# Mixed rows rounded in two token parts, first tiles in the order of free banks, six resident weights rounded by ScalarE

## Chip, cores and metric

One core of a Trainium2 chip runs the whole program. The metric is the device time of one execution in microseconds (us), the median of several runs, lower is better. On this core TensorE multiplies matrices into PSUM (8 banks, called 0 to 7 here), VectorE, ScalarE and GpSimd work elementwise (GpSimd is POOL in the profile, VectorE DVE, ScalarE ACT), and SyncE (SP) issues loads. Each engine runs its own list of instructions in order and waits for the others by semaphores.

## The reference

Two blocks follow each other: one of dilated attention and a state space mixer, and one of two hybrid layers on 1024 tokens and 256 context tokens. The change touches only the end of each hybrid layer:

```python
def hybrid_layer(x, xc, ..., w_in, ..., w_out, ln_g, ln_b, need_ctx):
    ...                                   # projections h @ w_in and three branches
    y = jnp.concatenate([y_conv, y_ret, y_na], axis=-1) @ w_out
    x_new = layer_norm(DEEPNORM_ALPHA * x + gate[:, None] * y, ln_g, ln_b)
    if not need_ctx:
        return x_new, None
    ...                                   # the same for the 256 context tokens
```

Layer 0 needs the context rows (1280 tokens, `TT`), layer 1 does not (1024 tokens, `S`). The mixed rows are the concatenated `y`, 1024 channels in 8 blocks of 128 (`k` = 0 to 7: 0 and 1 the convolution, 2 to 4 the retention, 5 to 7 the neighbourhood attention).

## The kernel before

All float32 products are made of three passes on rounded parts: each factor is split into a rounded part `hi` and the rest `lo`, and `hi*hi + lo*hi + hi*lo` is summed in PSUM (`PASSES`, `res_mul`).

**The mixer** (`mix_pe`, `mix_act`, `mix_dve`). TensorE computes the projections part by part (L1441) into banks 0 and 1 and places the steps of retention and attention between them at counts written out by hand. In the last segment (group `j` = 6, the convolution, beside attention heads `hp` = 2) the last slot `q` = 7 has the parts of tokens 0 to 511, 512 to 1023 and, in layer 0, 1024 to 1279. ScalarE empties a part (L1646 for slot 7). The last attention outputs are multiplied out of PSUM by VectorE (`evacuate`, L1988), after that the last step of the convolution, "times z" (L1943), writes channel block 1.

**The mixed rows.** `mixed_act` (L2321) rounds `Y2[:, k]` into `act_hi[:, k]` over all tokens of the layer in one cast for each k, in the order `CONV_LAST` = 2, 3, 4, 5, 6, 7, 0, 1. It starts when the last projection is done (`slot_used`), because `act_hi` also holds the input of the projections. `mixed_dve` (L2329) subtracts and writes `act_lo`. VectorE does the first two (`EARLY_Y` = 2) ahead of "times z" and the other six after its stage mark.

**The weights of `w_out`.** SyncE loads a weight block of 128x1024 into one of two buffers `w_raw` by parity (L2366), after the block two before it has been split (`slot_split`). `keep` on GpSimd splits slots 0 and 1 into the usual `w_hi`, `w_lo` (L2476, L2479; slot 1's buffer comes free with the last projection), waits until TensorE, ScalarE and VectorE have all passed the stage mark (`stage_done`), and then, for slots 2 to 7, writes `hi` (L2604) and `lo` (L2606) to six resident places `RES_L` in the room of the mixer's tensors.

**The product and the norm.** `res_first` runs over the 8 channel blocks and, in each, over token tiles 0 to 3, tile t in banks 2t and 2t+1: 6 matmuls of 512 columns for each tile and block, 24 a block (L407). A tile is done with the last block (i = 7), tile 0 after 7 blocks and 6 matmuls, 174 in all. Then follow tiles 4 to 9 (layer 0) or 4 to 7 one after the other. `ln_dve` takes a tile: times gate (L2200), plus residual row x (L2204), statistics, norm (L2221). `ln_act` first loads gate, gain and bias rows and two rows of x (L2137, L2138, L2139, L2116), in layer 0 the next layer's modulation ahead of them (L2300), squares (L2121), stores a tile (L2129) and loads the next x (L2116). ScalarE comes to these loads when all `y_lo` are there.

Of the kernel before, what the change touches and what calls it, by code (L numbers as in the profile page):

```python
# [133 lines left out]
def build(nc, io, out):  # L134
    x_in = io["x"].rearrange("b s d -> (b s) d")
    ctx = ExitStack()
    with ctx:
# [272 lines left out]
                        ins.then_inc(slot_used, 1)  # L410
            return ins

        def res_first(pe, slot0, res, split=None, order=IN_ORDER):

            for i, k in enumerate(order):
                if split is not None:
                    pe.wait_ge(y_lo, split + i + 1)
                pe.wait_ge(slot_split, slot0 + i + 3)
                for t in range(4):
                    ins = res_mul(pe, res, i, k, t, 2 * t, used=(i >= 2 and t == 3))  # L420
                    if i == KT - 1:
                        ins.then_inc(r_mul, 1)
# [868 lines left out]
        def inner_parts(l, j, i):  # L1291
# [2 lines left out]
            slots = sum(4 if b < 6 else 8 for a in range(2) for b in range(N_GROUPS) if (a, b) < (l, j)) + PARTS[l][j][i][0]  # L1294
            return HALVES_DONE + n - slots

        def n_mms(l, j):
            return 24 * len(PARTS[l][j])

# [318 lines left out]
        def mix_act(act, l):  # L1618
# [116 lines left out]
            def nat_segment(hp):  # L1735
                j = hp + 4
                b0, u0, h0, marks = block_base(l, hp), head_base(l, hp), half_base(l, hp), nat_marks(l, hp)
                logs = LOG2 if hp < 2 else LOG2_LAST

                def probs(n, h):  # L1740
                    log, st = logs[n % 2][h], STAT2[:, n % 2, h]
                    w = 64 * window_of(n)[1]
                    act.wait_ge(u_negmax, u0 + (2 * n + h + 1) - U_DONE)
                    if w > 0:
                        C.activation(log[:, 0:w], log[:, 0:w], ACT.Exp, bias=st[:, 4:5],  # L1745
                                     accum_out=st[:, 0:1]).then_inc(u_probs, 1)
                    C.activation(log[:, 640:N_LOG], psum[:, 3 + 2 * h, 64:64 + CTX], ACT.Exp, bias=st[:, 4:5],
                                 accum_out=st[:, 1:2]).then_inc(u_probs, 1)

                def take_pt(n, h):  # L1750
                    act.wait_ge(u_turned, u0 + (2 * n + h + 1))
                    act.wait_ge(u_out, b0 + n)
                    c0 = 0 if n < GRID_BLOCKS else 640
                    C.copy(PT2[h][:, c0:N_LOG], flat(6, 2)[:, c0:N_LOG]).then_inc(u_pt, 1)  # L1754

                if hp == 0:
                    slow = dict(allow_slow_non_contiguous=True)
                    act.wait_ge(r_done, 3 * l + 3)
                    act.dma_start(NMASK[:, :], io["c_nmask"]).then_inc(n_mask, 16)
                    for k in range(3):  # L1760
                        act.dma_start(CW[:, :, k], io["conv_w_2"][l, k].rearrange("(c p) -> p c", p=P), **slow).then_inc(v_const, 16)
                    act.dma_start(CW[:, :, 3], io["conv_b_2"][l].rearrange("(c p) -> p c", p=P), **slow).then_inc(v_const, 16)
                    load_bias(1)
                if hp == 1:
                    act.wait_ge(u_evac, b0)
                    load_bias(2)
                evacs(j, 0, NAT_A)
                act.wait_ge(v_turned, VT_DONE + 6 * l + 2 * hp + 2)
                C.copy(VR2[:, 8:10].rearrange("p a c -> p (a c)"), psum[:, 4, 0:2 * P]).then_inc(v_rows[0], 1)
                evacs(j, NAT_A, NAT_B)  # L1770
                probs(0, 0)
                probs(0, 1)
                at = NAT_B
                for n in range(NB[l]):
                    for h in range(2):
                        x = marks[2 * n + h]
                        evacs(j, at, x)
                        at = x
                        take_pt(n, h)
                        if n + 1 < NB[l]:  # L1780
                            probs(n + 1, h)
                evacs(j, at, n_mms(l, j))

            act.dma_start(CON[:, :], io["c_ret"]).then_inc(p_const, 16)
# [275 lines left out]
        def ln_rows(tok, con):  # L2060
            return lambda t: tok[t * P:(t + 1) * P, :] if t < NT else con[(t - NT) * P:(t - NT + 1) * P, :]

        def ln_pe(pe, l):

            base, n0 = F_DONE + 10 * l, T_DONE + 10

            def tile(t, last=False):
                if l == 0:
                    pe.wait_ge(f_scaled, base + (t - 3 if t < 6 else t - 1))
                    res_tile(pe, RES_L, t, 2 * (t % 2), last, CONV_LAST)  # L2070
                else:
                    pe.wait_ge(f_scaled, base + t - 3)
                    res_tile(pe, RES_L, t, 2 * (t % 4), last, CONV_LAST)

            def turn(t):
                n = n0 + t
                if t < 2:
                    pe.wait_ge(f_scaled, base + t + 3)
                else:
                    pe.wait_ge(t_full_act, n - 1)  # L2080
                    pe.wait_ge(t_full_dve, n - 1)
                pe.wait_ge(f_sum, base + t + 1)
                turn_row(pe, n, L_N[:, t % 4])

            res_first(pe, SLOT_L3[l] + 32, RES_L, Y_DONE + KT * l, CONV_LAST)
            if l == 0:
                tile(4)
                turn(0)
                turn(1)
                tile(5)  # L2090
                turn(2)
                turn(3)
                tile(6)
                turn(4)
                tile(7)
                turn(5)
                tile(8)
                turn(6)
                tile(9, True)
                turn(7)  # L2100
                pe.wait_ge(f_scaled, base + 9)
                mix_pe(pe, 1, 0)
                turn(8)
                turn(9)
            else:
                tile(4)
                tile(5)
                tile(6)
                tile(7, True)
# [171 lines left out]
        LNX = (ln_rows(x2, io["ctx_2"][0]), ln_rows(x3, xc3))  # L2281
        LNO = (ln_rows(x3, xc3), ln_rows(out.rearrange("b s d -> (b s) d"), None))

        EARLY_Y = 2

        def hybrid_pe(pe, l):
            mix_pe(pe, l)
            stage_mark(pe)
# [18 lines left out]
                nc.vector.tensor_scalar(gain[:, 0], gain[:, 0], 1.0, None, ALU.add).then_inc(t_gain, 1)  # L2307
            dve.wait_ge(t_gain, 2 * (l + 1))

        def mixed_act(act, l):  # L2310

            act.wait_ge(slot_used, SLOT_L3[l] + 32 + 2)
            cols = (TT, S)[l]
            for k in CONV_LAST:
                if k == 2:
                    act.wait_ge(r_done, 3 * l + 3)
                if k == 5:
                    act.wait_ge(u_evac, block_base(l, 2) + NB[l])
                if k < 2:
                    act.wait_ge(v_chain, V_CHAIN * l + V_CHAIN // 2 * (k + 1))  # L2320
                nc.scalar.copy(act_hi[:, k, 0:cols], Y2[:, k, 0:cols]).then_inc(y_hi, 1)  # L2321

        def mixed_dve(dve, l, i0, i1):

            cols = (TT, S)[l]
            for i in range(i0, i1):
                k = CONV_LAST[i]
                dve.wait_ge(y_hi, Y_DONE + KT * l + i + 1)
                nc.vector.tensor_tensor(act_lo[:, k, 0:cols], Y2[:, k, 0:cols], act_hi[:, k, 0:cols].bitcast(F32),  # L2329
                                        ALU.subtract).then_inc(y_lo, 1)  # L2330

        def hybrid_act(act, l):
            act.wait_ge(n_padded, 16 * 7 * (l + 1))
            mix_act(act, l)
            stage_mark(act)
            mixed_act(act, l)
            act.wait_ge(y_lo, Y_DONE + KT * (l + 1))
            act.wait_ge(stage_done, 3 * (7 + 2 * l))
            if l == 0:
                load_gains(act, 1)  # L2340
            ln_act(act, l, LNX[l], LNO[l])
            if l == 0:
                stage_mark(act)
            else:
                stage_end(act, 10)

        def hybrid_dve(dve, l):
            mix_dve(dve, l)
            stage_mark(dve)
            mixed_dve(dve, l, EARLY_Y, KT)  # L2350
            if l == 0:
                add_gains(dve, 1)
            ln_dve(dve, l)
            if l == 0:
                stage_mark(dve)
            else:
                stage_end(dve, 10)
# [106 lines left out]
        def _(pool):  # L2464
# [124 lines left out]
            def keep(slot0, res, stage):  # L2589
# [8 lines left out]
                for k in range(2, KT):  # L2598
                    n = slot0 + k
                    hi, lo = res[k - 2]  # L2600
                    if stage == 2 and k >= 5:
                        pool.wait_ge(y_lo, 2 * (k - 4))
                    pool.wait_ge(slot_loaded[k % 2], 16 * (n // 2) + 16)
                    G.tensor_tensor(hi[:, :], w_raw[:, k % 2], one[:, 0:1].to_broadcast([P, 1024]), ALU.mult).then_inc(slot_hi, 1)  # L2604
                    pool.wait_ge(slot_hi, n + 1)
                    G.tensor_tensor(lo[:, :], w_raw[:, k % 2], hi[:, :].bitcast(F32), ALU.subtract).then_inc(slot_split, 1)  # L2606

# [1049 lines left out]
```

## Time and profile before

| | us |
|---|---|
| median of 3 runs | 3405.25 (3405.14 to 3410.74) |
| the profiled execution | 3414.51 |
| its span, first to last instruction | 3412.9 |
| TensorE busy | 3259.5 (96%) |
| VectorE busy | 1400.0 (41%) |
| ScalarE busy | 1239.5 (36%) |
| GpSimd busy | 828.9 (24%) |
| share of TensorE in the chain that ended last | 85% |

The mean granted TensorE clock is 0.981 of full speed. A busy share says what an engine does over the whole span and not what limits a stretch of it, so the rows below are read by stretch. The end of the mixer of layer 0 lies at about 2571 us, that of layer 1 at about 3296 us of the span.

### The profile page before, as it was taken

What the parts mean: (1) busy time and instruction counts of PE and PEld (TensorE: products, weight loads), DVE (VectorE), ACT (ScalarE), POOL (GpSimd) and SP (SyncE); (2) the same over time, 40 slices, a digit from 0 to 9 for tenths busy, and PEclk for the clock granted to TensorE, in tenths of its full rate; (3) what the DMA queues carried; (4) which work ended last, traced back from release to release, by engine and by line L of the source; (5) the groups of instructions that cost most, each with busy time, mean ns of one, the idle gap of its engine ahead of it and who ended that gap; (6) DMA issues with size and microseconds to landing.
All of it is one profiled execution on the core that took longest, in us unless ns stands there. A gap on an engine that the chain in (4) does not pass through costs nothing.

```text
span 3412.9 us, 49149 instructions
## 1 busy us (share of the span) xinstructions
PE 3259.5 (96%) x19726; PEld 2603.1 (76%) x19726; DVE 1400.0 (41%) x3290; ACT 1239.5 (36%) x2573; POOL 828.9 (24%) x419
## 2 busy tenths in 40 slices
PE   5999999999999998999999899999999999999997
PEld 4777777788887877778878777777887777777775
DVE  3233131321213125489233344454545724455554
ACT  4444434344433434321322322255332423244431
POOL 1145445211111131223332211100224111111240
PEclk9999999999999998999999999999999999999998
DMA  5313233244533233223624200011003310111113
GB/s 137 73 41 83 57 83 79 57 120 117 139 93 107 78 107 109 77 78 109 212 80 142 72 26 26 26 37 30 26 26 111 118 47 25 32 37 36 32 51 122
DMA packets 324519, 261.01 MB, mean 76 GB/s; under 512 B 75269, under 2 KB 288537, under 8 KB 324298
## 3 DMA queue, kind: packets, MB, share of 16 engines
q10 hardware_dynamic: 122156, 143.83, 14.2%
q1 hardware_dynamic: 202142, 114.09, 12.0%
q8 instruction: 157, 2.57, 0.3%
q14 instruction: 64, 0.52, 0.0%
HBM read 220.89 MB, written 48.58 MB: 79 GB/s over the span
## 4 chain that ended last, share of the span: by engine, by line
PE 85%; DVE 5%; DMA 4%; ACT 2%; SPq 1%; issue 1%; POOL 1%; ACTq 1%; DVEq 0%
PE psum L2651 24%; PE psum L1441 24%; PE psum L407 11%; PE psum L329 5%; PE psum L1553 2%; PE psum L2664 2%; PE psum L1573 2%; PE psum L2708 2%; PE psum L1562 2%; PE psum L2690 2%; DMA arena<-x 1%; DMA arena<-weight_rows 1%; PE psum L1478 1%; PE psum L2853 1%; SPq L2410 1%
## 5 line engine op out<-in xcount | busy, mean ns | idle before, releaser
L2485 POOL TENSOR_TENSOR w_lo<-w_raw,w_hi 128x1024 fp32r<-128x1024 f32 x122 | 294.8, 2416 | 1607.2 <-ACT w_hi L2948 825.8
L1441 PE MATMUL psum<-act_hi,w_hi 128*128 128x512 f32 (+1 forms) x1376 | 514.3, 374 | 10.8 <-DVE act_lo L469 5.9
L2651 PE MATMUL psum<-act_hi,w_hi 128*128 128x512 f32 x1280 | 506.4, 396 | 10.4 <-ACTq L2912 5.8
L2651 PE MATMUL psum<-act_lo,w_hi 128*128 128x512 f32 x1280 | 508.8, 397 | 0.0
L1441 PE MATMUL psum<-act_lo,w_hi 128*128 128x512 f32 (+1 forms) x1376 | 507.9, 369 | 0.0
L1441 PE MATMUL psum<-act_hi,w_lo 128*128 128x512 f32 (+1 forms) x1376 | 506.4, 368 | 0.0
L2651 PE MATMUL psum<-act_hi,w_lo 128*128 128x512 f32 x1280 | 505.0, 395 | 0.0
L3408 DVE CUSTOM_DVE_ANT_0 arena<-psum,arena 128x128 f32<-128x128 f32 (+1 forms) x384 | 112.0, 347 | 490.9 <-PE psum L2690 335.4
L1441 PEld LDWEIGHTS psum<-act_hi,w_hi 128*128 128x128 f32 x1376 | 260.5, 189 | 65.6 <-issue 16.3
L1441 PEld LDWEIGHTS psum<-act_hi,w_lo 128*128 128x128 f32 x1376 | 260.2, 189 | 47.3 <-issue 7.0
L1441 PEld LDWEIGHTS psum<-act_lo,w_hi 128*128 128x128 f32 x1376 | 260.8, 190 | 45.2 <-issue 9.0
L2651 PEld LDWEIGHTS psum<-act_hi,w_hi 128*128 128x128 f32 x1280 | 241.8, 189 | 67.9 <-issue 10.9
L2651 PEld LDWEIGHTS psum<-act_lo,w_hi 128*128 128x128 f32 x1280 | 241.8, 189 | 60.7 <-issue 12.1
L2651 PEld LDWEIGHTS psum<-act_hi,w_lo 128*128 128x128 f32 x1280 | 241.7, 189 | 55.2 <-issue 5.9
L2476 POOL TENSOR_TENSOR w_hi<-w_raw,one 128x1024 fp32r<-128x1024 f32 x48 | 95.3, 1984 | 698.9 <-PE psum L1441 294.7
L1169 ACT ACTIVATE arena<-psum 128x512 f32<-128x512 f32 x144 | 133.0, 925 | 184.8 <-PE psum L2651 141.1
L2957 ACT ACTIVATE arena<-arena 128x128 f32<-128x128 f32 (+1 forms) x384 | 168.5, 441 | 75.3 <-DVE arena L3408 74.7
L3005 ACT COPY arena<-psum 128x1024 f32<-128x1024 f32 (+1 forms) x96 | 83.7, 872 | 280.1 <-PE psum L2708 225.4
L1754 ACT COPY arena<-psum 128x896 f32<-128x896 f32 (+1 forms) x108 | 91.5, 847 | 164.5 <-PE psum L1573 118.2
L2479 POOL TENSOR_TENSOR w_lo<-w_raw,w_hi 128x1024 fp32r<-128x1024 f32 x48 | 123.3, 2568 | 3.8
L1745 ACT ACTIVATE arena<-arena 128x512 f32<-128x512 f32 (+1 forms) x96 | 72.3, 753 | 123.5 <-DVE arena L1970 123.5
L329 PE MATMUL psum<-w_hi,act_hi 128*128 128x512 f32 x256 | 100.8, 394 | 5.9 <-DVE act_lo L469 3.5
(372 smaller groups left out, 5493.4 us busy)
## 6 DMA issues: line engine op xcount, KB each, us to landing
w_raw<-in_attn_w_in SPq DMA_DIRECT2D x80, 512.0 KB, 3.8
w_raw<-in_w_in SPq DMA_DIRECT2D x64, 512.0 KB, 4.0
spare<-in_w_mod ACTq DMA_DIRECT2D x24, 1024.0 KB, 8.1
x<-arena ACTq DMA_DIRECT2D x24, 512.0 KB, 2.9
arena<-x ACTq DMA_DIRECT2D x24, 512.0 KB, 4.8
arena<-in_x ACTq DMA_DIRECT2D x16, 512.0 KB, 5.3
arena<-weight_rows ACTq DMA_DIRECT2D x16, 512.0 KB, 6.8
w_raw<-in_ssm_w_in SPq DMA_DIRECT2D x16, 512.0 KB, 3.8
```

Source lines behind the costliest of these rows:

```text
L329: ins = nc.tensor.matmul(psum[:, t, :], a[:, k, t * P:(t + 1) * P], w[:, par, i * 512:(i + 1) * 512], start=(k == 0 and a is act_hi and w ...
L407: ins = nc.tensor.matmul(psum[:, bank + c, :], a[:, k, t * P:(t + 1) * P], w[:, c * 512:(c + 1) * 512], start=(i == 0 and w is hi and a is ...
L1169: return nc.scalar.activation(dst, src, ACT.Copy, scale=SCALE if p % 3 == 0 else 1.0)
L1441: ins = nc.tensor.matmul(psum[:, n % 2, 0:c], w[:, slot % 2, k * P:(k + 1) * P], a[:, k, c0:c0 + c], start=(m == 0), stop=(m == 23))
L1754: C.copy(PT2[h][:, c0:N_LOG], flat(6, 2)[:, c0:N_LOG]).then_inc(u_pt, 1)
L2476: G.tensor_tensor(w_hi[:, par], w_raw[:, par], one[:, 0:1].to_broadcast([P, 1024]), ALU.mult).then_inc(slot_hi, 1)
L2479: G.tensor_tensor(w_lo[:, par], w_raw[:, par], w_hi[:, par].bitcast(F32), ALU.subtract).then_inc(slot_split, 1)
L2485: G.tensor_tensor(w_lo[:, par], w_raw[:, par], w_hi[:, par].bitcast(F32), ALU.subtract).then_inc(slot_split, 1)
L2651: ins = nc.tensor.matmul(psum[:, h % 2, :], w[:, (3 + j) % 2, k * P:(k + 1) * P], a[:, k, c:c + 512], start=(m == 0), stop=(m == 23))
L2957: nc.scalar.activation(lg, lg, ACT.Exp, scale=-1.0, bias=st[:, 2 + h, u:u + 1], accum_out=st[:, h, u:u + 1]).then_inc(u_probs, 1)
L3005: nc.scalar.copy(PT.rearrange("p a (h c) -> p a h c", h=2)[:, :, :, 0:c], psum[:, 4:6, :].rearrange("p a (h c) -> p a h c", h=2)[:, :, :, ...
L3408: nc.vector.tensor_tensor_reduce(LOG[:, a, h * 256:h * 256 + P * nk], psum[:, 2 + h, 256 * a:256 * a + P * nk], BIAS[:, h, bias_cols(g, u) ...
```

## The change

1. The mixed rows are rounded and subtracted in two token parts: first tokens 0 to 511 of all 8 channel blocks, then the rest (512 to 1279, or to 1023 in layer 1): 16 casts and 16 subtractions a layer in place of 8 and 8. `EARLY_Y` becomes 3. The first three casts are issued inside the mixer, once tokens 0 to 511 of the last slot are projected (`half_done`), ahead of ScalarE's emptying of the remaining parts. VectorE subtracts three ahead of "times z".
2. `res_first` takes the tiles of a block in the order 2, 3, 1, 0 (the last block in the order 0 to 3). For its first block it waits for each tile's banks separately (`banks_free`).
3. For slots 2 to 7 ScalarE writes `hi` by a copy (`round_rows`), with two casts of the second token part between one slot and the next. GpSimd keeps only the `lo`. ScalarE comes to its loads of the norm after the last of these and all `y_lo`.

```diff
-        def res_first(pe, slot0, res, split=None, order=IN_ORDER):
+        def res_first(pe, slot0, res, split=None, order=IN_ORDER, free=None):
...
                 pe.wait_ge(slot_split, slot0 + i + 3)
-                for t in range(4):
+                for t in range(4) if free is None or i == KT - 1 else (2, 3, 1, 0):
+                    if free is not None and i == 0:
+                        free(t)
...
+                if hp == 2:
+                    x = max(at, 24 * (LAST_SLOT[l] + 1))
+                    evacs(j, at, x)
+                    at = x
+                    mixed_act(act, l, 0, EARLY_Y)
                 evacs(j, at, n_mms(l, j))
...
+        def banks_free(pe, l):
+
+            def free(t):
+
+                if t == 2:
+                    pe.wait_ge(u_probs, half_base(l, 2) + halves_before(2 * NB[l]))
+                if t == 3:
+                    pe.wait_ge(u_pt, head_base(l, 2) + 2 * NB[l])
+                if t == 1:
+                    pe.wait_ge(u_evac, block_base(l, 2) + NB[l])
+                if t == 0:
+                    for b in range(2):
+                        pe.wait_ge(g_evac[b], EVACS_DONE + parts_before(l, N_GROUPS) // 2)
+            return free
...
-            res_first(pe, SLOT_L3[l] + 32, RES_L, Y_DONE + KT * l, CONV_LAST)
+            res_first(pe, SLOT_L3[l] + 32, RES_L, Y_DONE + 2 * KT * l, CONV_LAST, banks_free(pe, l))
+            pe.wait_ge(y_lo, Y_DONE + 2 * KT * (l + 1))
...
+        def mixed_cols(l, i):
+
+            return CONV_LAST[i % KT], slice(0, 512) if i < KT else slice(512, (TT, S)[l])
+
+        def round_rows(act, n, hi):
+
+            act.wait_ge(slot_loaded[n % 2], 16 * (n // 2 + 1))
+            act.wait_ge(slot_hi, n)
+            nc.scalar.copy(hi[:, :], w_raw[:, n % 2]).then_inc(slot_hi, 1)
+
+        def mixed_act(act, l, i0, i1):
+
+            for i in range(i0, i1):
+                k, cols = mixed_cols(l, i)
+                if i == 0:
+                    act.wait_ge(half_done, inner_parts(l, 6, LAST_SLOT[l]) + 1)
                     act.wait_ge(r_done, 3 * l + 3)
-                if k == 5:
+                if i == EARLY_Y:
+                    act.wait_ge(slot_used, SLOT_L3[l] + 32 + 2)
                     act.wait_ge(u_evac, block_base(l, 2) + NB[l])
-                if k < 2:
+                if i < KT and k < 2:
                     act.wait_ge(v_chain, V_CHAIN * l + V_CHAIN // 2 * (k + 1))
-                nc.scalar.copy(act_hi[:, k, 0:cols], Y2[:, k, 0:cols]).then_inc(y_hi, 1)
+                nc.scalar.copy(act_hi[:, k, cols], Y2[:, k, cols]).then_inc(y_hi, 1)
...
-            mixed_act(act, l)
-            act.wait_ge(y_lo, Y_DONE + KT * (l + 1))
+            mixed_act(act, l, EARLY_Y, KT)
             act.wait_ge(stage_done, 3 * (7 + 2 * l))
+            for k in range(2, KT):
+                round_rows(act, SLOT_L3[l] + 32 + k, RES_L[k - 2][0])
+                if k < 6:
+                    mixed_act(act, l, KT + 2 * k - 4, KT + 2 * k - 2)
+            act.wait_ge(y_lo, Y_DONE + 2 * KT * (l + 1))
...
-            mixed_dve(dve, l, EARLY_Y, KT)
+            mixed_dve(dve, l, EARLY_Y, 2 * KT)
...
-                    G.tensor_tensor(hi[:, :], w_raw[:, k % 2], one[:, 0:1].to_broadcast([P, 1024]), ALU.mult).then_inc(slot_hi, 1)
+                    if stage < 7:
+                        G.tensor_tensor(hi[:, :], w_raw[:, k % 2], one[:, 0:1].to_broadcast([P, 1024]), ALU.mult).then_inc(slot_hi, 1)
                     pool.wait_ge(slot_hi, n + 1)
```

## Rows read from the trace of the kernel before

**Rows 1.** Chain that ended last, in order of time (start us, us, what), layer 0.
```profile
2604.62 7.31 DMA w_raw<-in_w_out
...
2618.29 1.23 DVE arena L2200
...
2627.98 3.96 DMA arena<-x
```

**Rows 2.** The same view, end of layer 1's mixer.
```profile
3299.31 43.34 PE psum L407 x174
```

**Rows 3.** Timeline of TensorE (start, us, what, count, idle before and releaser), layer 0.
```profile
2574.95 1.22 PE L407 MATMUL psum<-w_hi,act_hi 128*128 128x512 f32 x2 [3.44 <-DVE act_lo L2329]
...
2578.38 0.63 PE L407 MATMUL psum<-w_hi,act_lo 128*128 128x512 f32 x2
2578.84 0.62 PE L407 MATMUL psum<-w_lo,act_hi 128*128 128x512 f32 x2
...
2599.16 0.70 PE L407 MATMUL psum<-res_l_hi,act_hi 128*128 128x512 f32 x2 [0.30 <-POOL res_l_lo L2606]
```

**Rows 4.** The same view, layer 1.
```profile
3299.31 1.22 PE L407 MATMUL psum<-w_hi,act_hi 128*128 128x512 f32 x2 [3.17 <-DVE act_lo L2329]
...
3305.36 0.62 PE L407 MATMUL psum<-w_hi,act_lo 128*128 128x512 f32 x2
```

**Rows 5.** Busy time in two windows; after POOL: PEclk (granted clock), DMA share, GB/s.
```profile
2574.90:2578.40 3.50, 3.45 (x9) 2.73 (x10) 3.50 (x1) 3.50 (x4) 2.24 (x1) 0.53 0.03 4
3299.00:3305.30 6.30, 5.99 (x14) 4.74 (x15) 6.15 (x4) 5.71 (x6) 3.94 (x2) 0.51 0.27 83
```

**Rows 6.** Timeline of VectorE in narrow windows, layer 0.
```profile
2570.65 0.29 DVE L1988 TENSOR_TENSOR arena<-psum,arena 128x128 f32<-128x128 f32 x1 [9.03 <-PE psum L1573]
...
2573.39 1.51 DVE L2329 TENSOR_TENSOR act_lo<-arena,act_hi 128x1280 fp32r<-128x1280 f32 x1 [2.45 <-ACT act_hi L2321]
...
2578.41 1.55 DVE L1943 TENSOR_TENSOR arena<-arena 128x1024 f32<-128x1024 f32 x2
...
2583.26 3.69 DVE L2329 TENSOR_TENSOR act_lo<-arena,act_hi 128x1280 fp32r<-128x1280 f32 x1
```

**Rows 7.** The same view, layer 1.
```profile
3294.65 0.29 DVE L1988 TENSOR_TENSOR arena<-psum,arena 128x128 f32<-128x128 f32 x1 [9.23 <-issue]
...
3298.01 1.24 DVE L2329 TENSOR_TENSOR act_lo<-arena,act_hi 128x1024 fp32r<-128x1024 f32 x1 [3.07 <-ACT act_hi L2321]
```

**Rows 8.** Timeline of GpSimd, layer 0.
```profile
2571.65 1.89 POOL L2476 TENSOR_TENSOR w_hi<-w_raw,one 128x1024 fp32r<-128x1024 f32 x1 [10.65 <-PE psum L1441]
2573.62 3.51 POOL L2479 TENSOR_TENSOR w_lo<-w_raw,w_hi 128x1024 fp32r<-128x1024 f32 x1
...
2602.20 2.40 POOL L2606 TENSOR_TENSOR res_l_lo<-w_raw,res_l_hi 128x1024 fp32r<-128x1024 f32 x1
```

**Rows 9.** Timeline of ScalarE, both layers (ACTq rows are issues of loads).
```profile
2571.54 0.38 ACT L1646 ACTIVATE arena<-psum 128x256 f32<-128x256 f32 x1 [3.04 <-PE psum L1441]
...
2600.40 3.27 ACTq L2300 DMA_DIRECT2D arena<-mod_rows  x4
...
2606.05 1.30 ACTq L2116 DMA_DIRECT2D arena<-x  x2
...
3322.56 0.82 ACTq L2137 DMA_DIRECT2D arena<-mod_rows  x2
...
3324.60 2.09 ACTq L2116 DMA_DIRECT2D arena<-x  x2
```

**Rows 10.** Groups, 3296.5 to 3305 (busy us, mean ns); issues 2560 to 2625 (to landing).
```profile
L2321 ACT CAST act_hi<-arena 128x1024 fp32r<-128x1024 f32 x8 | 7.8, 1041 | 0.3 <-issue 0.2
...
w_raw<-in_w_out SPq DMA_DIRECT2D x6, 512.0 KB, 3.5
```

**Rows 11.** Landing of the x loads (L2116), 2590 to 2660, then 3320 to 3350.
```profile
DMA to landing us min/median/max: 4.0/5.6/10.7
...
DMA to landing us min/median/max: 10.8/10.8/10.8
```

More of the change, by code:

```diff
@@ L1295, in inner_parts @@
             return HALVES_DONE + n - slots
+        EARLY_Y = 3
+        LAST_SLOT = [PARTS[l][6].index((7, 0, 512, False)) for l in range(2)]
         def n_mms(l, j):
@@ L2282, in build @@
         LNO = (ln_rows(x3, xc3), ln_rows(out.rearrange("b s d -> (b s) d"), None))
-        EARLY_Y = 2
         def hybrid_pe(pe, l):
@@ L2308, in add_gains @@
             dve.wait_ge(t_gain, 2 * (l + 1))
[L2310 to L2315, printed above, removed]
+        def mixed_cols(l, i):
[9 more added lines that the diff above has]
+                    act.wait_ge(half_done, inner_parts(l, 6, LAST_SLOT[l]) + 1)
                     act.wait_ge(r_done, 3 * l + 3)
-                if k == 5:
+                if i == EARLY_Y:
+                    act.wait_ge(slot_used, SLOT_L3[l] + 32 + 2)
                     act.wait_ge(u_evac, block_base(l, 2) + NB[l])
-                if k < 2:
+                if i < KT and k < 2:
                     act.wait_ge(v_chain, V_CHAIN * l + V_CHAIN // 2 * (k + 1))
-                nc.scalar.copy(act_hi[:, k, 0:cols], Y2[:, k, 0:cols]).then_inc(y_hi, 1)
+                nc.scalar.copy(act_hi[:, k, cols], Y2[:, k, cols]).then_inc(y_hi, 1)
         def mixed_dve(dve, l, i0, i1):
-            cols = (TT, S)[l]
             for i in range(i0, i1):
-                k = CONV_LAST[i]
-                dve.wait_ge(y_hi, Y_DONE + KT * l + i + 1)
-                nc.vector.tensor_tensor(act_lo[:, k, 0:cols], Y2[:, k, 0:cols], act_hi[:, k, 0:cols].bitcast(F32),
+                k, cols = mixed_cols(l, i)
+                dve.wait_ge(y_hi, Y_DONE + 2 * KT * l + i + 1)
+                nc.vector.tensor_tensor(act_lo[:, k, cols], Y2[:, k, cols], act_hi[:, k, cols].bitcast(F32),
                                         ALU.subtract).then_inc(y_lo, 1)
```

## The prediction

> **What bounds the kernel now.** TensorE is busy nearly all the time, so the question is where it waits or runs slowly, and what a shift there is worth. I read the chain of work that ended last over the ends of the two mixers, then TensorE's timeline there, then the timelines of the engines it waits for. Three things show.
>
> First, between the last projection and the first tile TensorE sits idle for 3.44 us in layer 0 and 3.17 us in layer 1, each time for VectorE's first `act_lo` [rows 3, 4]. That subtraction comes late because ScalarE starts its casts only after it has emptied the last part, at 2571.92 [rows 9], and VectorE needs 1.51 us for 1280 columns (1.24 for 1024) [rows 6, 7].
>
> Second, the granted clock after the gap is 0.53 and 0.51, the lower level of 1.2 GHz [rows 5]. In layer 0 the matmuls from 2574.95 to 2578.38 are 8, in layer 1 those from 3299.31 to 3305.36 are 14 [rows 3 to 5]. At full clock two matmuls take 0.46 us (2578.38 to 2578.84) [rows 3]. So the slow stretch cost 3.43 - 1.84 = 1.6 us in layer 0, and 6.05 - 3.2 = 2.85 us in layer 1.
>
> Third, GpSimd is nearly as late as TensorE in layer 0. The chain runs over its splits and over the last weight load of 7.31 us [rows 1]. From the first tile's start to VectorE's L2200 are 2618.29 - 2574.95 = 43.3 us, less 1.6 for the clock 41.7. Layer 1's 174 matmuls took 43.34 - 2.85 = 40.5 [rows 2]. The difference of 1.2 us are TensorE's two waits for a `lo` (idle 0.30 each, with the restart around them; one is shown) [rows 3]. Layer 1 has none: its chain is matmuls alone up to L2200 [rows 2].
>
> Behind the first L2200 both layers go on as a chain of VectorE and loads of x (3.96 us for one) [rows 1]. TensorE's later tiles hang on that chain or run beside it, so what the first L2200 wins reaches the end, if nothing else is late.
>
> **A law that I use.** VectorE's two-input operations and GpSimd's operations take turns. 1280 columns take 1.51 us alone and 3.69 beside GpSimd; a `lo` takes 2.40 alone and 3.51 beside VectorE, a `hi` 1.89 [rows 6, 8]. The 3.69 is 1.4 of its own and the other's 2.3. I take it that each waits for the other's running operation. The Trainium skill says so in "SBUF — State Buffer", section "SBUF: two separate sides": an exclusive lock, held for the full instruction. That speaks against this change: it cuts 8 subtractions into 16, and each piece can wait for a whole GpSimd operation. By that rule each of the 8 more pieces can cost a wait, and VectorE's list could grow. By the rows a wait is at most 2.4 us, so 8 more would be 19 us in a layer; but there can't be more waits than GpSimd operations beside them, and those fall from 14 to 8 (slot 1's two and six `lo`). I count the waits one by one below.
>
> **Part 1, early casts.** A cast of 512 columns is half of 1.04 us and some fixed time, 0.6 at most [rows 10]. ScalarE idles 3.04 us before its last emptying in layer 0 [rows 9], so three casts (1.8 us) hide there; without that cover they would delay the emptying, and banks 0 and 1 with it, by 1.8. VectorE is still held by the last attention output, which ends at 2570.94 and 3294.94 [rows 6, 7]. Its first piece of 512 columns costs 0.70 (1.24 - 512 columns at 1.05 ns, the slope between 1.51 and 1.24). So `act_lo` is there at 2571.65, against a last projection that ended at 2574.95 - 3.44 = 2571.51: idle 0.2 with the semaphore, gain **3.2**. In layer 1 it is there at 3295.65, before the projection's end at 3299.31 - 3.17 = 3296.14: idle 0.1, gain **3.1**. After a gap this short I expect no slow clock: gain **1.6 and 2.85**. Bounds for that: none of it, or all.
>
> **Part 2, order of tiles.** Banks 4 to 7 and 2, 3 are free by 2570.94, banks 0, 1 at 2571.92 in layer 0; tile 0 is now fourth, 4 us later. The waits cost nothing. Had the order stayed, TensorE would wait some 0.3 us in layer 0 and 0.6 in layer 1 for the emptying of bank 0 or 1.
>
> **Part 3, what is late next.** Slot 1 can't be split before the last projection: GpSimd starts at 2571.65 and was done at 2577.13 [rows 8]. TensorE's first block takes 24 matmuls at 0.23 = 5.5 us, so it needs slot 1 at 2577.2. VectorE now stands in GpSimd's way earlier. By the law: piece 2 to 2572.3, `hi` to 2574.1, piece 3 to 2574.7, `lo` to 2577.0. That just holds. In layer 1 the `hi` waits for a piece (0.5) and the `lo` for "times z" (1.2, since that one no longer comes behind long subtractions): done at about 3302.2 against a need at 3301.8. Cost 0 and **0.4**; bounds 0 and 2 each.
>
> "Times z" in layer 0 begins after that `lo` and ends near 2578.4, against 2578.41 + 1.55 = 2579.96 before [rows 6]. Behind it wait the cast of channel block 1, the stage mark, ScalarE's six roundings and GpSimd's six `lo`. ScalarE: cast to 2579.0, rounding of slot 2 (1.04) to 2580.1; GpSimd's `lo` waits for a piece (0.7) and ends at 2583.2. TensorE needs it at 2571.7 + 48 matmuls = 2582.6. Cost **0.6 to 0.7** in layer 0 (bounds 0 and 2.5); in layer 1 slot 2 is ready at about 3305.2, needed at 3307.7, cost 0.
>
> Slots 3 to 7: a buffer is loaded again after the `lo` two slots before. One turn of a parity is load 3.5 [rows 10], rounding 1.04, wait for a piece up to 0.9, `lo` 2.4, in all 7.2 to 8 us for a use of 11.2 us (48 matmuls). So the two waits of layer 0 for a `lo` go, gain **1.2**. Slot 7's rounding ends after three turns from 2577.0, the first longer by 1 for the casts ahead of it, the last without its `lo`: 2577.0 + 9.0 + 8.0 + 5.0 = 2599. In layer 1, from 3302.2 and with shorter casts, 3302.2 + 8 + 7.5 + 4.6, some 3322.
>
> **ScalarE's queue.** The loads of the norm stand behind this: 2599 against 2600.40, and 3322 against 3322.56 [rows 9]. They move by 1.4 and 0.5 us, the tile by 5. The first x row in layer 0 was issued at 2606.05 and landed within 10.7 (10.2 taken, by 2616.2) [rows 9, 11]; now by 2614.8 at the old speed. L2204 needs it 1.25 us after L2200, at 2613.1 + 1.25 = 2614.4. The old speed was beside the last two weight loads, which now lie earlier, so I take it as in time; bound 0 to 0.4. Layer 1: 3324.1 + 10.8 = 3334.9 against a need at 3338.4, in time.
>
> **Sum.** Layer 0: -3.2 - 1.6 - 1.2 + 0.7 = -5.3. Layer 1: -3.1 - 2.85 + 0.4 = -5.5. Together **-10.8 us**. The profiled execution would take 3414.5 - 10.8 = 3403.7, the span 3402.1. The profiled execution is 9.3 us above the median, and the sum is a difference, so I take it off the median: 3405.25 - 10.8 = **3394.4**.
>
> **Rivals.**
> *A, starved start.* The first two splits under the lock come late by their upper bounds, and TensorE's wait brings the slow clock back. For it: two of three deadlines above hold by less than 0.7 us. Against it: the 0.30 us wait at 2599.16 was followed by a pair of matmuls of nearly usual length (0.70 against 0.63) [rows 3]. Price: 1.8 and 1.6 more of waiting, and the clock gains gone (1.6 + 2.85), of which half: -10.8 + 3.4 + 2.2 = -5.2, 3400.0.
> *B, loads of the norm.* They start 3 us later than I have them in both layers. Then layer 0 wins 2618.29 + 1.25 - 2617.8 = 1.7, and layer 1 3342.65 + 1.25 - 3337.9 = 6.0, capped at 5.5: -7.2, 3398.0. For it: they now stand behind six loads and six roundings.
> *C, slower.* The chain load, rounding, `lo` becomes the bound: each load takes 7.3, as the last one of layer 0 did beside the norm's loads [rows 1], in place of 3.5. Three turns later by 3.8 each put the norm's loads 11.4 us behind 2599 and 3322. From there the first x row lands at 2606.05 - 1.4 + 11.4 + 10.2 = 2626.2 against 2619.5 before (+6.7), and at 3324.1 + 11.4 + 10.8 = 3346.3 against 3343.9 (+2.4): +9.1, 3414.4. It decides once these loads start 3.3 us (layer 0) and 8.5 us (layer 1) later than before. Against it: six loads in the old kernel took 3.5 in the median, and the norm's loads can't run beside them now.
> *D, it doesn't do what it says.* The first piece waits as before, for something that the trace puts on the attention's end; the splits gain what the pieces lose: 3405, within 0.2%.
>
> **Chances.** Forecast 0.60 (range of its own 3391 to 3398: all bounds of part 3, clock kept), A 0.17, B 0.10, C 0.06, D 0.07. 0.2% is 6.8 us and about what a measurement of this kernel can tell from no change, so faster means under 3398.4: the forecast nearly whole (0.59), B and A in part (0.08 and 0.05), 0.72. Slower is C, 0.06. Within 0.2% the rest, 0.22. The range reaches over A and B and leaves out C, D and the best tail: 3390.5 to 3401.
>
> **What the profile would show.** Right: TensorE's idle time before its first L407 under 0.5 us in both layers, in tile order 2, granted clock near 1.0 there; the first L2200 some 5 us closer behind the last projection; no L2604 beside L2606 in the norm's stretch. Part 3: short waits of L407 on L2479 or L2606 in blocks 1 and 2 only. Wrong: a clock near 0.5 after the mixer (A), L2204 waiting for `arena<-x` at tile 0 (B, C), weight loads over 5 us (C).

## Result and profile after

| | us |
|---|---|
| kernel before, 18 runs beside it | 3410.36 (3405.14 to 3413.81) |
| changed kernel, 18 runs | 3402.05 (3395.42 to 3408.85) |
| ratio | 0.9977, 95% interval 0.9970 to 0.9984 |
| profiled execution of the changed kernel, its span | 3399.8, 3398.0 |

The change wins 8.3 us, where 10.8 were forecast, and the time lies 1.05 us above the stated range. The three runs from which I started, which are among the 18, had a low median: 3405.25, against 3410.36 over 18. From the latter the forecast would have been 3399.6.

The two spans differ by 14.9 us, far more than the change brings. To keep other scatter out I measure a **stretch**: from the end of the last projection (start of the first L407 less its idle time) to the first operation of the norm (`gated`, L2200 before, L2226 after). Both ends come from the timelines of TensorE and VectorE.

| profile | layer 0 | layer 1 |
|---|---|---|
| before | 46.8 | 46.6 |
| after | 44.4 | 41.1 |

The stretches explain 2.4 + 5.5 = 7.9 us. Of the other 7.0, 5.2 lie ahead of layer 0's last projection (2571.51 against 2566.33), in code that the change does not touch, and 1.8 between the two stretches (the second and third profiles of the kernel before, below, show what those are).

Timeline of TensorE after (start, us, what, count, idle before): last projection and first tile of layer 0, then of layer 1, to compare with [rows 3, 4].

```profile
2566.05 0.28 PE L1446 MATMUL psum<-act_hi,w_lo 128*128 128x256 f32 x1
2566.59 0.70 PE L407 MATMUL psum<-w_hi,act_hi 128*128 128x512 f32 x2 [0.26 <-DVE act_lo L2363]
2567.13 0.62 PE L407 MATMUL psum<-w_hi,act_lo 128*128 128x512 f32 x2
...
3287.03 0.70 PE L407 MATMUL psum<-w_hi,act_hi 128*128 128x512 f32 x2 [0.26 <-DVE act_lo L2363]
```

The gap is 0.26 us in both layers, where it was 3.44 and 3.17. The granted clock in the 10 us behind it is 1.00 twice, where it was 0.53 and 0.51 [rows 5] (columns: window, length, busy time of PE, PEld, DVE, ACT, POOL, then PEclk, DMA share, GB/s):

```profile
2566.60:2576.60 10.00, 10.00 (x44) 8.31 (x45) 9.85 (x8) 5.96 (x10) 6.74 (x3) 1.00 0.17 54
3287.10:3297.10 10.00, 10.00 (x44) 8.03 (x45) 9.74 (x7) 5.96 (x10) 8.12 (x3) 1.00 0.20 61
```

Timeline of VectorE after, to compare with [rows 6]: the early pieces, "times z" (L1953), the other 13 pieces, and the norm's first operations in layer 0, then in layer 1.

```profile
2565.68 3.58 DVE L2363 TENSOR_TENSOR act_lo<-arena,act_hi 128x512 fp32r<-128x512 f32 x3
2569.19 3.75 DVE L1953 TENSOR_TENSOR arena<-arena 128x1024 f32<-128x1024 f32 x2
2573.09 23.32 DVE L2363 TENSOR_TENSOR act_lo<-arena,act_hi 128x512 fp32r<-128x512 f32 x13
...
2610.68 1.23 DVE L2226 TENSOR_TENSOR arena<-psum,arena 128x1024 f32<-128x1024 f32 x1 [6.75 <-DMA arena<-in_ln_b]
2612.13 1.22 DVE L2230 SCALAR_TENSOR_TENSOR arena<-arena 128x1024 f32<-128x1024 f32 x1 [0.22 <-DMA arena<-x]
...
3327.89 1.23 DVE L2226 TENSOR_TENSOR arena<-psum,arena 128x1024 f32<-128x1024 f32 x1 [16.57 <-PE psum L407]
```

Here the two layers part. In layer 1 the norm is released by TensorE, as before. In layer 0 it is released by the load of the bias row, and then waits 0.22 us for x. The chain in order of time says how (start, us, what):

```profile
2589.39 7.03 DVE act_lo L2363 x3
...
2597.48 3.54 ACTq L2324
...
2603.95 8.08 DMA arena<-x
...
2612.13 1.24 DVE arena L2230 x2
```

The chain does not touch TensorE: VectorE's last pieces, ScalarE's issues of the next layer's modulation rows (L2324), the norm's loads, the norm. ScalarE's timeline has the same, to compare with [rows 9]:

```profile
2591.11 1.05 ACT L2342 CAST res_l_hi<-w_raw 128x1024 fp32r<-128x1024 f32 x1 [1.92 <-DMA w_raw<-in_w_out]
2596.45 5.21 ACTq L2324 DMA_DIRECT2D arena<-mod_rows  x4
2601.68 1.27 ACTq L2163 DMA_DIRECT2D arena<-mod_rows  x2
...
2603.47 0.45 ACTq L2165 DMA_DIRECT2D arena<-in_ln_b  x1
```

Slot 7's rounding ends at 2592.16, 25.8 us after the last projection. But the queue of loads starts only 4.3 us later, when the last `act_lo` is there, and the four issues of L2324 take 5.21 us where they took 3.27. The bias row (L2165) is issued last of the four constants for which VectorE waits ahead of its first tile, and lands 7.1 us after its issue, at 2610.6. On GpSimd only the `lo` of slots 2 to 7 is left, each behind ScalarE, to compare with [rows 8]:

```profile
2566.48 2.24 POOL L2514 TENSOR_TENSOR w_hi<-w_raw,one 128x1024 fp32r<-128x1024 f32 x1 [10.65 <-PE psum L1446]
2568.80 2.73 POOL L2517 TENSOR_TENSOR w_lo<-w_raw,w_hi 128x1024 fp32r<-128x1024 f32 x1
...
2582.14 2.48 POOL L2645 TENSOR_TENSOR res_l_lo<-w_raw,res_l_hi 128x1024 fp32r<-128x1024 f32 x1 [2.06 <-ACT res_l_hi L2342]
```

TensorE waits for none of them. Its waits in layer 0's first blocks are one row, the 0.3 us for `act_lo`.

### The profile page after: what moved, and what is told of

It is laid out like the page before. It is cut to its first block, busy times and chain, and to the rows that moved or that the text cites. A ratio compares the mean times of both kernels' runs of the same rounds, so it can differ in the third digit from the quotient of the medians.

```text
span 3398.0 us, 49208 instructions
## 1 busy us (share of the span) xinstructions
PE 3249.6 (96%) x19726; PEld 2596.3 (76%) x19726; DVE 1408.3 (41%) x3306; ACT 1253.5 (37%) x2601; POOL 797.8 (23%) x407
## 4 chain that ended last, share of the span: by engine, by line
PE 85%; DVE 5%; DMA 4%; ACT 2%; SPq 1%; issue 1%; ACTq 1%; POOL 0%; DVEq 0%
PE psum L2690 24%; PE psum L1446 24%; PE psum L407 10%; PE psum L329 5%; PE psum L1558 2%; PE psum L1578 2%; PE psum L2703 2%; PE psum L2747 2%; PE psum L1567 2%; PE psum L2729 2%; DMA arena<-x 1%; DMA arena<-weight_rows 1%; PE psum L1483 1%; PE psum L2892 1%; SPq L2448 1%
## 5 line engine op out<-in xcount | busy, mean ns | idle before, releaser
L1446 PEld LDWEIGHTS psum<-act_hi,w_lo 128*128 128x128 f32 x1376 | 260.0, 189 | 47.2 <-issue 7.0
L1446 PEld LDWEIGHTS psum<-act_lo,w_hi 128*128 128x128 f32 x1376 | 260.5, 189 | 45.2 <-issue 9.0
```

What stands on the lines that cost most here:

```text
L1446: ins = nc.tensor.matmul(psum[:, n % 2, 0:c], w[:, slot % 2, k * P:(k + 1) * P], a[:, k, c0:c0 + c], start=(m == 0), stop=(m == 23))
```

## Experiments

My theory after the result: TensorE's side of the forecast came true in both layers, and in layer 0 its gain is cut off by the loads of the norm, which stand behind VectorE's last piece and ScalarE's other issues. Rivals: the splits of the weights, the memory traffic, or the clock. Times are medians beside runs of the kernel before on the same chip.

| run | layer 0 | layer 1 | time | ratio to before (95%) |
|---|---|---|---|---|
| constants early | 41.1 | 41.1 | 3402.9 | 0.9976 (0.9967 to 0.9986) |
| GpSimd rounds | 52.8 | 45.2 | 3416.88 | 1.0017 (1.0007 to 1.0026) |
| rounding alone | 46.9 | 43.9 | 3408.61 | 0.9991 (0.9982 to 1.0000) |
| casts late | 44.8 | 43.3 | 3408.3 | 0.9992 (0.9983 to 1.0002) |
| before, second profile | 46.9 | 44.9 | 3408.02, one run | |
| changed, again | 42.1 | 41.1 | 3402.6 | 0.9974 (0.9965 to 0.9983) |
| constants early, again | 41.7 | 41.1 | 3400.94 | 0.9970 (0.9958 to 0.9982) |
| pairs | 41.2 | 41.1 | 3400.63 | 0.9971 (0.9962 to 0.9981) |
| tiles in order | 41.9 | 41.5 | 3401.74, one run | |
| modulation rows last | 40.9 | 41.1 | 3399.81 | 0.9968 (0.9956 to 0.9980) |
| pairs and constants early | 40.9 | 41.1 | 3402.5 | 0.9976 (0.9965 to 0.9987) |
| before, third profile | 48.0 | 46.5 | 3408.86, one run | |

The kernel before had 3411.3 to 3411.4 us beside them.

**The constants of the norm, loaded early.** In the changed kernel the loads of `F_GATE` and `F_LN` move from `ln_act` to `hybrid_act`, and with `load_gains` ahead of the wait for `y_lo`:

```diff
+            if l == 0:
+                load_gains(act, 1)
+            for i in range(2):
+                act.dma_start(F_GATE[:, i], spread_rows(mod_rows[l, i, 2048:3072])).then_inc(f_const, 16)
+            act.dma_start(F_LN[:, 0], spread_rows(io["ln_g_2"][l])).then_inc(f_const, 16)
+            act.dma_start(F_LN[:, 1], spread_rows(io["ln_b_2"][l])).then_inc(f_const, 16)
             act.wait_ge(y_lo, Y_DONE + 2 * KT * (l + 1))
-            if l == 0:
-                load_gains(act, 1)
             ln_act(act, l, LNX[l], LNO[l])
```

and `hybrid_dve` waits for its own `y_lo` ahead of `ln_dve`.

> The changed kernel with one edit: ScalarE issues the next layer's modulation rows and the gate, gain and bias rows of the norm before it waits for the last act_lo; only the x rows stay behind that wait. I measure a stretch in both layers: from the end of the last projection to the first operation of the norm (46.8 and 46.6 us before, 44.4 and 41.1 in the changed kernel). Theory 1 (ScalarE's queue of loads is what layer 0 waits for): layer 0's stretch falls from 44.4 to 40.6 to 41.0, which is what TensorE's 174 matmuls take, and layer 1 stays at 41.1; the whole kernel wins some 3.5 us over the changed one, 11 to 12 over the one before (ratio about 0.9966). Rival (the memory traffic of the next layer's weights holds these loads, whenever they are issued): layer 0 stays at 43.5 or more, ratio 0.9975.

Layer 0's stretch fell from 44.4 to 41.1, layer 1's stayed: that is theory 1, and against the rival on memory traffic. But 3402.9 us is no gain over the changed kernel, whose interval overlaps. So it ran again, beside the changed kernel.

> The constants of the norm loaded early, once more and beside the changed kernel. Its first profile had layer 0's stretch at 41.1 us (44.4 in the changed kernel), but its time was no shorter (3402.9 against 3402.1). Theory 1 (3.3 us are won and the executions scatter by more than that ahead of the first stretch): 3 us under the changed kernel here, stretches 41.1 and 41.1. Rival (the win is given back further on): stretches the same, but time equal again, and the profile shows a longer way from the norm of layer 0 to the end of layer 1's mixer than 676 us.

> The changed kernel once more, timed beside the next one on the same chip. Stretches 44.4 and 41.1 within 0.3 again, since neither has a gap that could let the clock fall. About 3402 to 3403 us.

Now 3400.94 against 3402.6 us, with overlapping intervals: a gain of 1.7 that the timed runs don't separate from none. The way from layer 0's norm to layer 1's last projection is 676.1 us in each of the three profiles (3281.94 - 2605.85, 3285.12 - 2608.99, 3286.77 - 2610.68), so nothing is given back there. What my expectation missed is that the changed kernel's own stretch isn't fixed: 44.4 in one profile, 42.1 in the next. The second profile's ScalarE:

```profile
2593.55 1.05 ACT L2342 CAST res_l_hi<-w_raw 128x1024 fp32r<-128x1024 f32 x1 [2.97 <-DMA w_raw<-in_w_out]
2595.49 3.15 ACTq L2324 DMA_DIRECT2D arena<-mod_rows  x4
2598.67 2.16 ACTq L2163 DMA_DIRECT2D arena<-mod_rows  x2
```

The four issues took 3.15 us in place of 5.21, and VectorE's 13 pieces 21.13 in place of 23.32. With the edit the stretch is 41.1 and 41.7, without it 44.4 and 42.1: 1.9 us by the means of two profiles each. The bias row still released the norm both times; it landed 7.9 and 8.7 us after its issue. So this edit alone does not rule out the memory traffic, and the next one is the sharper test.

**The modulation rows, loaded last.** `load_gains` moves behind the norm's own loads, to where `ln_act` waited for it, its wait and VectorE's two additions (`add_gains`) to the end of the norm, ahead of `take(0)`:

```diff
             if l == 0:
-                act.wait_ge(t_gain, 4)
+                load_gains(act, 1)
             square(0)
...
             if l == 0:
+                act.wait_ge(t_gain, 4)
                 take(0)
...
             if l == 0:
+                add_gains(dve, 1)
                 take(0)
```

> The changed kernel with the next layer's modulation rows (4 issues, 3.2 to 5.2 us of ScalarE's queue) moved behind the norm's own loads, and VectorE's two additions on them behind the first four tiles. All loads still wait for the last act_lo. Theory 1 (these issues ahead of the constants hold the norm of layer 0): constants are there 3 to 5 us sooner, layer 0's stretch 41.0 to 41.5 in place of 42.1 to 44.4, layer 1's 41.1, whole kernel 1 to 2 us under the changed one. Rival (the last act_lo, not the issues): layer 0 stays above 42.

```profile
2591.77 1.05 ACT L2344 CAST res_l_hi<-w_raw 128x1024 fp32r<-128x1024 f32 x1 [2.07 <-DMA w_raw<-in_w_out]
2597.04 0.82 ACTq L2163 DMA_DIRECT2D arena<-mod_rows  x2
...
2600.35 9.40 ACTq L2326 DMA_DIRECT2D arena<-mod_rows  x4
```

The loads start as late as before (2597.04, 30.2 us after the last projection at 2566.87), yet the stretch is 40.9 and VectorE's first operation of the norm is released by TensorE:

```profile
2607.77 1.23 DVE L2227 TENSOR_TENSOR arena<-psum,arena 128x1024 f32<-128x1024 f32 x1 [10.76 <-PE psum L407]
```

The last `act_lo` was as late here as in the first profile of the changed kernel (30.1 us after the last projection both times). So the issues of L2324 ahead of the constants, on top of that lateness, were what mattered, and 40.9 is what TensorE needs in layer 0. This is the fastest kernel here (3399.81), though its interval overlaps that of the changed one.

**Two channel blocks for one instruction.** The second token part has 4 casts and 4 subtractions in place of 8 each:

```diff
-            return CONV_LAST[i % KT], slice(0, 512) if i < KT else slice(512, (TT, S)[l])
+            if i < KT:
+                return CONV_LAST[i], slice(CONV_LAST[i], CONV_LAST[i] + 1), slice(0, 512)
+            k = CONV_LAST[2 * (i - KT)]
+            return k, slice(k, k + 2), slice(512, (TT, S)[l])
...
-                nc.scalar.copy(act_hi[:, k, cols], Y2[:, k, cols]).then_inc(y_hi, 1)
+                nc.scalar.copy(act_hi[:, ks, cols], Y2[:, ks, cols]).then_inc(y_hi, 1)
```

> The changed kernel with the second token part cast and subtracted for two channel blocks by one instruction, 4 casts and 4 subtractions in place of 8 and 8. Theory 1 (under the exclusive turns VectorE's pieces each wait for a GpSimd operation, and that makes act_lo, ScalarE's loads and layer 0's norm late): last act_lo in layer 0 some 2 to 3 us sooner than 30.1 us after the last projection, layer 0's stretch 42 to 43 in place of 44.4, layer 1's the same 41.1. Rival (the last act_lo waits for the last weight, not for turns): 44.4 again.

Layer 0's stretch is 41.2, below what I expected, and 3400.63 us. The last `act_lo` came 27.6 us after the last projection (2596.81 - 2569.22), against 30.1 and 27.9 in the changed kernel's two profiles. Against the second it won almost nothing there, so this doesn't show that fewer pieces are the cause: ScalarE's roundings moved too (slot 7 ended at 2595.85). I leave it open.

**Both edits** (pairs, and the constants early), with the code of the two diffs above.

> Both edits in the changed kernel: constants of the norm loaded ahead of the wait for the last act_lo, and the second token part two channel blocks at a time. Theory 1 (TensorE's 174 matmuls are the floor of a stretch): 40.8 to 41.1 in both layers, no more than with one of the edits; about 3400 us, 2 us under the changed kernel. Rival (each edit brings its own gain): 39 to 40 in layer 0.

40.9 and 41.1, and TensorE releases the norm in both layers: its matmuls are the floor. Theory 1 holds for the stretches, not for the time: 3402.5 us, with an interval that takes in the changed kernel and the other versions. Execution to execution the same kernel moves by 6 to 13 us, and the last 2 us can't be seen against that with this many runs.

**GpSimd rounds again (part 3 undone).** GpSimd makes `hi` in every stage, as before:

```diff
-                round_rows(act, SLOT_L3[l] + 32 + k, RES_L[k - 2][0])
...
-                    if stage < 7:
+                    if stage < 17:
```

> The changed kernel with part 3 undone: GpSimd again writes hi and lo of the six resident weights, parts 1 and 2 stay. Theory 1 (ScalarE's rounding is needed, since GpSimd's chain of 36 us becomes the bound when TensorE starts earlier): layer 0's stretch 44.8 us or more, with TensorE waiting for res_l_lo in several blocks; layer 1's 42 to 43. Whole kernel 2 to 4 us slower than the changed one. Rival (splits hide anyway and part 3 is worth nothing): 44.4 and 41.1 as in the changed kernel.

The whole kernel is slower than the one before, by layer 0 (52.8 against 46.8 to 48.0); layer 1's 45.2 lies within the 44.9 to 46.6 of the kernel before. Both are worse than theory 1 had them, layer 0 by far. The cause is not the one I named: TensorE waited 0.2 us for a split in layer 0, once, and never in layer 1. The chain in layer 0 is VectorE again:

```profile
2599.61 12.16 DVE act_lo L2363 x5
...
2612.83 1.61 ACTq L2324
...
2624.28 1.22 DVE arena L2226
```

```profile
2578.23 33.53 DVE L2363 TENSOR_TENSOR act_lo<-arena,act_hi 128x512 fp32r<-128x512 f32 x13
```

Five pieces in 12.16 us are 2.4 us each, for pieces of under 1 us of their own. GpSimd's twelve operations stand between these 13 pieces without a pause, and the last `act_lo` is there 40.3 us after the last projection (28.9 in the kernel before). The bias row, issued at 2616.71, lands 7.5 us later and releases the norm. Layer 1 goes the same way: its 13 pieces end 36.9 us after the last projection, the bias row is issued at 3340.53 and lands 6.9 us later, at the norm's start of 3347.43. Taking turns by whole operations is the rule of the Trainium skill, "SBUF — State Buffer", section "SBUF: two separate sides" (an exclusive lock, held for the full instruction); by that rule, the trace agrees. Parts 1 and 2 without part 3 lose by it. Part 3 pays it back by taking six operations off GpSimd.

**The rounding alone (part 3 in the kernel before).** `round_rows` as in the change, called behind the eight casts; GpSimd makes only `lo`:

```diff
             mixed_act(act, l)
-            act.wait_ge(y_lo, Y_DONE + KT * (l + 1))
             act.wait_ge(stage_done, 3 * (7 + 2 * l))
+            for k in range(2, KT):
+                round_rows(act, SLOT_L3[l] + 32 + k, RES_L[k - 2][0])
+            act.wait_ge(y_lo, Y_DONE + KT * (l + 1))
```

> The kernel before with part 3 alone: ScalarE writes hi of slots 2 to 7 after its eight casts, GpSimd only lo; rows in one part, tiles in order. Theory 1: the gap and the slow clock stay (3.4 and 3.2 us idle), only the two waits of 1.2 us for a lo in layer 0 go: stretches 45.6 and 46.6, kernel 1 us faster than before, within noise. Rival (GpSimd's chain is the real bound of layer 0, so part 3 carries the gain): layer 0 at 44 or less.

Layer 0 46.9: the wait for a split is gone, and no gain with it, since the slow clock was longer in this execution (14 matmuls at the lower level, in place of 8). From the first tile to L2200 are 2621.39 - 2577.90 = 43.5 us, less 2.85 for the clock 40.6, where the kernel before had 41.7: the 1.1 us are there, and the clock took them back. Layer 1 43.9 against an expected 46.6: the gap was 3.18 us, and the clock did not fall.

```profile
3302.40 0.73 PE L407 MATMUL psum<-w_hi,act_hi 128*128 128x512 f32 x2 [3.18 <-DVE act_lo L2329]
3302.96 0.62 PE L407 MATMUL psum<-w_hi,act_lo 128*128 128x512 f32 x2
```

The same gap in [rows 4] was followed by 14 slow matmuls. The rival (part 3 carries layer 0) is out.

**The casts late.**

```diff
+                evacs(j, at, n_mms(l, j))
                 if hp == 2:
-                    x = max(at, 24 * (LAST_SLOT[l] + 1))
-                    evacs(j, at, x)
-                    at = x
                     mixed_act(act, l, 0, EARLY_Y)
-                evacs(j, at, n_mms(l, j))
```

> The changed kernel with the three early casts moved behind ScalarE's last emptying; everything else as changed. TensorE's gap before the first tile is then emptying, cast and subtraction, about 1.9 us in layer 0 and 2.1 in layer 1, in place of 0.26. Theory 1 (a gap of 2 us brings the slow clock, as the waits of 2.1 us in layer 0's norm did): granted clock near 0.5 after it, layer 1's stretch 41.1 + 1.8 + 2 to 3 = 45 to 46. Rival (only gaps over 3 us do): clock stays at 1.0 and layer 1's stretch is 42.9. Layer 0: 46 in both, as its loads shift with ScalarE.

The gap is 2.64 us in both layers, longer than the 1.9 and 2.1 expected. VectorE's first piece was issued behind a GpSimd `hi` of 1.89 us that started at 3293.75 in layer 1, and it could not end before that one: another turn that I had left out. And one gap had both outcomes (windows of 3 us behind it, layer 0 and layer 1):

```profile
2575.40:2578.40 3.00, 3.00 (x7) 2.42 (x8) 3.00 (x2) 1.61 (x4) 2.12 (x1) 0.50 0.00 0
3296.30:3299.30 3.00, 3.00 (x13) 2.49 (x14) 3.00 (x2) 1.83 (x4) 2.15 (x1) 1.00 0.00 0
```

Granted clock 0.50 in one and 1.00 in the other. Neither theory stands as I put it. Layer 1's stretch grew by the gap alone, 43.3 - 41.1 = 2.2 us. Layer 0's came to 44.8, not 46: TensorE released the norm there, and 44.8 is its 40.9, 2.4 more of gap and the 1.6 of a slow clock over 8 matmuls. The whole kernel is 5.7 us slower than the changed one (3408.3 against 3402.6), of a gain of 8.8: the early casts carry most of it.

**The kernel before, twice more.**

> The kernel before once more, unchanged, for its profile. Theory 1 (the slow clock after a gap of about 3 us is chance: the run with part 3 alone had a gap of 3.18 us in layer 1 without it, the late casts a gap of 2.64 with it in layer 0 and without it in layer 1): at least one of the two stretches differs from the first profile, layer 1 43.8 in place of 46.6 or layer 0 45.2 in place of 46.8. Rival (the kernel's own timing sets it): 46.8 and 46.6 again within 0.3.

> The kernel before a third time, for the clock after the gap. Layer 1's stretch was 46.6 and 44.9 with the same gap of 3.17 us. If the slow clock is chance it is again somewhere between 43.8 and 46.6; if it has two fixed values it is one of the two.

The gap of 3.17 or 3.18 us in layer 1 was followed by no slow matmul in the second profile and by about 14 in the third. Windows behind the gaps of the second profile:

```profile
2570.40:2576.40 6.00, 6.00 (x15) 4.70 (x16) 5.85 (x4) 6.00 (x6) 3.05 (x2) 0.52 0.30 90
3294.60:3300.60 6.00, 6.00 (x26) 4.98 (x27) 5.85 (x3) 5.41 (x6) 3.65 (x2) 1.00 0.27 87
```

In layer 1 with the full clock the stretch is 44.9, not 43.8: TensorE then runs into GpSimd's splits and waits, which it did not do in the first profile.

```profile
PE psum L407 <- DVE act_lo L2329: 3.2, 1, 3.2
PE psum L407 <- POOL res_l_lo L2606: 0.7, 1, 0.7
```

(the waits of TensorE there: us in total, times, longest). So part of a slow clock's cost was hidden behind the splits. In layer 0 the three profiles give 46.8, 46.9 and 48.0: 8, 14 and 14 slow matmuls, and behind them two waits of 0.3 us for a split, none, and one of 0.9.

The same happens further on. Behind a gap of 2.42 us in layer 0's norm the granted clock was 0.50 in the second profile (2652.20 to 2656.20) and 1.00 in the third (2652.70 to 2656.70), and the way from layer 0's norm to layer 1's last projection took 677.6 and 676.0 us. The first profile had 0.50 there too and 677.9 us, the changed kernel 676.1 and 676.3. These are the 1.8 us between the stretches. The changed kernel's two profiles don't have them; whether the change has a part in that is open. Ahead of layer 0's last projection the first profile was the odd one: it ended at 2571.51, in the other two at 2566.9.

**Tiles in order.**

```diff
-                for t in range(4) if free is None or i == KT - 1 else (2, 3, 1, 0):
+                for t in range(4) if free is None or i == KT - 1 else (0, 1, 2, 3):
```

> The changed kernel with part 2 undone in its order: tiles 0, 1, 2, 3 in every block, each still behind its own wait for free banks. Tile 0 now waits for ScalarE's last emptying. Theory (part 2 is worth only the emptying): TensorE idle 0.5 us in layer 0 and 0.7 in layer 1 in place of 0.26, layer 1's stretch 41.5 in place of 41.1. Rival (a longer wait ahead of the first tile, since bank order also hides the stage's end): idle 1.5 us or more.

Idle 0.56 and 0.78 us, released by ScalarE's last emptying, and 41.5 in layer 1. The order is worth 0.3 us in layer 1; the rival is out.

```profile
3288.15 0.71 PE L407 MATMUL psum<-w_hi,act_hi 128*128 128x512 f32 x2 [0.78 <-ACT arena L1651]
```

## Why the prediction was right or wrong

**Where TensorE waits**, right: both gaps closed to 0.26 us (0.2 and 0.1 forecast), against 3.44 and 3.17. The late casts bring 2.64 us back.

**The clock**, right in place, wrong in size as a steady term, and the agreement in layer 1 owes something to luck. I took 1.6 and 2.85 us from one execution. Over three profiles of the kernel before, the clock behind the same gap stayed slow for 8 to 14 matmuls in layer 0, for 14 in layer 1 twice and for none once. With the splits behind it the mean stretches are 47.2 and 46.0.

**Slots 1 and 2**, right within their bounds: waits of 0.6 to 0.7 and 0.4 were forecast, and none came. **Slots 3 to 7**: right, no wait; slot 7's rounding ended 25.8 and 27.0 us after the last projection in the two profiles, 27.5 forecast.

**ScalarE's queue**, wrong, and this is the step that failed: "The loads of the norm stand behind this: 2599", moving by 1.4 us and "in time". I let the queue start at slot 7's rounding and never worked out when the last `act_lo` comes, though the code waits for both. Measured, the queue started 30.1 us after the last projection in one profile and 27.9 in the other, where it was 28.9 before and 27.5 forecast. I also kept the issues at their old 3.27 us (measured 5.21 and 3.15), and I checked only the x row against L2204, not the bias row against L2200, which is needed 1.25 us sooner. In the kernel before that row was issued 33.8 us after the last projection and landed 8.4 us later, at 42.2, with 4.6 us to spare. By my queue it would have landed at 40.8, against a need at 41.5. It landed at 44.2 and 42.0, and the norm began at 44.4 and 42.1. With TensorE's floor of 40.9 us in layer 0, this cost 3.5 us in the first profile and 1.2 in the second.

**The lock** I weighed and then bounded by the number of GpSimd operations, but only for slots 1 and 2. Seen from the last projection the first piece started 2.5 us sooner than before (2565.68 - 2566.33 against 2573.39 - 2571.51), and the last one ended 1.2 us later in one profile and 1.0 sooner in the other. The run with GpSimd's roundings shows what the turns cost 16 pieces beside a GpSimd that never rests. How much of the changed kernel's late `act_lo` they make, with GpSimd's work cut, no run separates: the pairs gained 0.3 us against the second profile.

**The sum.** Layer 1: 5.5 forecast, 46.6 - 41.1 = 5.5 in the first pair of profiles. That is the profile from which I took the terms; against the mean of three, 46.0, it is 4.9. Layer 0: 5.3 forecast, 2.4 measured, and 4.0 by the means. By the means of the profiles, 93.2 us before (47.2 + 46.0) and 84.3 after (43.2 + 41.1), 8.9 us, which fits the 8.3 and 8.8 us of the two timed comparisons. Of the 7.6 us by which the time lies above the forecast, 2.5 are missing gain and 5.1 are the low median of the three runs from which I subtracted. The second is no error of mechanism, but a range of 10.5 us around a sum taken off three runs had no room for it.

Rival B, the loads of the norm, is what came, in layer 0 alone, and through the bias row more than through x (0.22 us behind it). Rivals A and C had nothing in the trace: no wait for splits, no clock near 0.5. D is refuted by the gap.

## What to carry to other kernels

When a stall is closed ahead of a long product, list every queue that the product's consumer waits for (loads, constants, the issues ahead of them) with its own last predecessor, and ask which is now within the gain; here a load that had 4.6 us to spare took 3.5 us of one layer's win in one execution and 1.2 in another. Where two engines take turns and the other never rests, the time goes by the number of instructions (13 pieces took 33.5 us, and 21.1 to 23.3 with GpSimd's roundings gone), so cutting work into pieces on one should come with fewer instructions on the other. Once the other has pauses, fewer pieces need not help: 9 in place of 13 took 20.8 us. Measure such a change by the stretch it touches, in more than one profile: the spans here scatter by more than the change is worth. And take a forecast off more than three runs.

## What the runs showed of the hardware that I had not expected

A gap of 3.17 to 3.18 us on TensorE was followed by about 14 matmuls at the lower clock in two executions and by none in two others (one of them the kernel with part 3 alone); a gap of 2.64 us had both outcomes within one execution. A gap of 2.42 us in layer 0's norm also had both outcomes, in two executions of the kernel before. Behind the gaps of 0.26 to 0.78 us no stretch had a slow matmul.

Four small loads issued by ScalarE (L2324) took 3.15, 3.51 and 5.21 us of its queue in different executions, and 9.40 behind the norm's loads (L2326 in that run); a single one was 3.54 us in the chain above.
